# One column product moved from TensorE to VectorE, filler multiplications in TensorE's waits, and a power table moved behind the first norm

## The chip, the cores and the metric

The kernel runs on one core of one Trainium2 chip. A core has four engines that matter here, each with its own instruction stream: TensorE (PE, matrix products, with its weight loads listed as PEld), VectorE (DVE), ScalarE (ACT) and the queue that issues DMAs (SP). They meet through semaphores. The metric is the device time of one execution in microseconds (us).

## The reference

Two layers of a diffusion block work on 256 context tokens and 256 latent tokens of width 1024.

```
silu(c) @ w_mod + b_mod      -> six vectors per layer: shift, scale, gate for two norms
a = rmsnorm(h, g) * (1 + scale) + shift
token mixer:   w_in -> Fourier branch, S5 scan branch, gates -> w_out
channel mixer: layer 0  silu(t @ w_gate) * (t @ w_up) @ w_down          (2816 hidden)
               layer 1  router, top 2 of 8 experts, each a SwiGLU of 3584
h = h + gate * branch
```

The product with `w_mod` is of two vectors only: the latent condition and the context condition. `w_mod` of both layers is 1024 x 12288, cut into 24 tiles of 1024 x 512 (2 MB each in fp32).

## The kernel before, in words

All activations lie transposed: 128 partitions by 8 blocks `k` of the width by 512 tokens. Weights stream through three ring slots of 2 MB (`ring`), in the order of the list `stream`: tile number n goes to slot n % 3 and its load waits on SP until the tile that was there three places earlier has had its last use. A load that waits holds up all loads listed behind it.

**Modulation tiles.** For each `w_mod` tile t, `mod_sums(t)` on TensorE multiplies the eight 128 x 512 blocks of the tile by eight columns each of `silu4`, four at a time in four column groups of the array, and sums them into bank 2. After four tiles ScalarE copies the bank (`mod_rows`) and `mod_turn` turns the rows to columns. Tiles 0 to 3 are needed by the first norm, 12 to 23 by the end of layer 0's channel mixer: they are interleaved there, one after each of the FFN tiles 1 to 12.

**The FFN of layer 0** has 19 weight tiles in four stretches: gate/up tiles 0 to 5, down tiles 6 to 9, gate/up tiles 10 to 14, down tiles 15 to 18. Every product is split in high and low parts: ScalarE makes the high part of a weight tile (`weights_high`, into `FWH`, two buffers), VectorE the low part (`weights_low`, into `ringl`), and TensorE adds high x high, high x low, low x high (`split_product`, lines L1722, L1726, L1729). VectorE also multiplies gate by up (`hid`, L1462) and makes `hidl` (L1340); ScalarE makes `hidh`. A gate/up tile gives two hidden blocks m, of 4 split products together.

**The norms.** `sums` on TensorE (L1738) adds the squares, ScalarE takes the root, VectorE the reciprocal, `inverse_rows` (L1748) spreads the result, VectorE multiplies (`norm`, L1305, 16 instructions), ScalarE adds the shift (`shift`), and only then the next product begins, one block k after the other. There are four such norms in the two layers; the last one is followed by the router: logits (L2057), transposes (L2062), ranks (L2068 to L2072), and the first gather of tokens for the experts (L2088).

**Before the first norm** VectorE computes the poles of the S5 branch (`poles`), their powers (`powers(0)`, L1162 to L1176), and then takes the modulation columns and gains (`mod_columns(0)`, `norm_gain`). After the norm come `tables(0)` and `in_powers(0, k)`, whose results TensorE transposes (`turn`, L1680) for the products "E" (L1918); those need `pack` too, which goes from the product `u` (L1829) through DRAM.

Of the kernel before, what the change touches and what calls it, by code (L numbers as in the profile page):

```python
# [58 lines left out]
FFN_MOD = 12  # L59
ITS = 2 * MB  # L60
# [48 lines left out]
def program(nc, a, out, bps, cks, gds, uds, yds):  # L109

    top = ExitStack()
    with top:
# [16 lines left out]
        epst = sb(top, "epst", [P, 1])  # L129
        L8 = sb(top, "L8", [P, 3, 32])  # L130
# [24 lines left out]
        mod_rows_done = sem("mod_rows_done")  # L155
        mod_rows_taken = sem("mod_rows_taken")
# [140 lines left out]
        for i, key in enumerate(ffn_tiles):  # L297
            stream += [key] + (mods(FFN_MOD + i - 1) if 0 < i <= ADA_TILES - FFN_MOD else [])
# [6 lines left out]
        stream_at = {k: i for i, k in enumerate(stream)}  # L305

# [123 lines left out]
        aTh = sb(ffn, "aTh", [P, KD, NT], F32R)  # L430
        ffn.close()
# [123 lines left out]
        def _(sp):  # L555
            sp.dma_start(silu_c[:], a["cT"]).then_inc(cond_in, 16)
            sp.dma_start(con[:, 0:C_FIRST], a["con"][:, 0:C_FIRST]).then_inc(con_in, 16)
            def ring_load(key):
# [18 lines left out]
                if n >= RING:  # L577
                    before = stream[n - RING]
                    if before[0] == "mod":
# [5 lines left out]
                sp.dma_start(ring[n % RING][:, 0:src.shape[-1]], src).then_inc(landed[n % RING], 16)  # L585
# [89 lines left out]
        def _(act):  # L675
# [118 lines left out]
            def weights_high(i):  # L794
# [6 lines left out]
                act.wait_ge(landed[n_ % RING], 16 * (n_ // RING + 1))  # L801
                w_ = tile_src(split_tiles[i]).shape[-1]
                nc.scalar.activation(FWH[i % 2][:, 0:w_], ring[n_ % RING][:, 0:w_], ACT.Copy).then_inc(w_high, 1)  # L803

            def out_weights_high(i):

                n_ = stream_at[out_tiles[i]]
                act.wait_ge(landed[n_ % RING], 16 * (n_ // RING + 1))
                nc.scalar.activation(OH0[:] if i == 0 else OHs[:, 1, :], ring[n_ % RING][:], ACT.Copy).then_inc(w_high, 1)
# [22 lines left out]
            for l in range(DEPTH):  # L832
# [101 lines left out]
                if l == 0:  # L934
                    ahead = 2
                    for part, size in enumerate(PARTS):
                        m0 = part * PARTS[0]
                        for m in range(m0, m0 + size):
# [5 lines left out]
                            if m % 2:  # L944
# [3 lines left out]
                                if 3 <= ahead < ADA_TILES - FFN_MOD + 3:  # L948
                                    mod_rows(FFN_MOD + ahead - 3)
                                ahead += 1  # L950
                        for t in range(4):
                            if ahead < len(split_tiles) - 1:
                                weights_high(ahead)
                            if 3 <= ahead < ADA_TILES - FFN_MOD + 3:
                                mod_rows(FFN_MOD + ahead - 3)
# [91 lines left out]
        def _(dve):  # L1047
# [9 lines left out]
            link(V.memset(epst[:], EPS))  # L1057

# [219 lines left out]

            def norm_gain(l, n_):
# [44 lines left out]
            def weights_low(i):  # L1324

                s_, w_ = stream_at[split_tiles[i]] % RING, tile_src(split_tiles[i]).shape[-1]
# [4 lines left out]
            def out_weights_low(i):  # L1331

                s_ = stream_at[out_tiles[i]] % RING
# [22 lines left out]
            for l in range(DEPTH):  # L1356
                t0 = CTX * l
                n_ = NT - t0
                if l == 0:
                    invert(0, 0)  # L1360
                    poles()
                    powers(0)
# [89 lines left out]
                if l == 0:  # L1452
# [3 lines left out]
                    ahead = 2  # L1456
                    for part, size in enumerate(PARTS):
                        m0 = part * PARTS[0]
                        for m in range(m0, m0 + size):
# [5 lines left out]
                            if m % 2:  # L1465
                                if m == m0 + size - 1:
                                    hidden_low(m, m0)
                                weights_low(ahead)
                                ahead += 1
                        for m in range(8):  # L1470
                            residual(("down" + str(part), l, m), l, m, 40, 0, part == 1)
                            if m % 2:
                                if ahead < len(split_tiles) - 1:
                                    weights_low(ahead)
                                ahead += 1
# [165 lines left out]
        def _(pe):  # L1641
            mm = nc.tensor.matmul
            def mod_sums(t):
# [4 lines left out]
                else:  # L1648
                    n = stream_at[("mod", 0, t)]
                    pe.wait_ge(landed[n % RING], 16 * (n // RING + 1))  # L1650
                    wv = ring[n % RING][:].rearrange("p (k c) -> p k c", k=KD)
# [6 lines left out]
                last.then_inc(mod_rows_done, 1)  # L1658

# [41 lines left out]
            def slot(key):  # L1701

                n = stream_at[key]
                pe.wait_ge(landed[n % RING], 16 * (n // RING + 1))
                return ring[n % RING]
# [604 lines left out]
```

## Time and profile before

| | us |
|---|---|
| median of 3 runs | 2082.3 (2082.17 to 2084.13) |
| the profiled execution, its own time | 2080.58 |
| its span, first to last instruction | 2078.8 |
| PE busy in the span | 2018.0 (97%) |
| DVE busy | 1399.3 (67%) |
| ACT busy | 939.7 (45%) |
| mean granted TensorE clock | 0.986 |

The time is the span and about 2 us around it. A busy TensorE is not one at its peak: the granted clock says at which of its two levels, 1.2 or 2.4 GHz, it ran; 1.00 is the upper.

### The profile page before, as it was taken

To read this page: it belongs to the slowest core of one execution; us is meant where nothing else is said; L and a number is where in the kernel's file an instruction comes from. 1 tells how busy PE (TensorE), PEld (TensorE's weight loads), DVE (VectorE), ACT (ScalarE), POOL (GpSimd) and SP (SyncE) were. 2 spreads that over 40 slices of the span, in tenths; PEclk is the share of its full clock that TensorE was granted. 3 is DMA by queue.
4 is the path that set the end of the run, shared out by engine and by line. 5 is a ranking of instruction groups with operands and counts; after the bars stand their busy time and mean duration, and the time that the engine had idled before them with its cause. 6 is when DMAs were issued, how large, how long until landed. Compare 5 with 4: busy or idle time off the path is not lost.

```text
span 2078.8 us, 24688 instructions
## 1 busy us (share of the span) xinstructions
PE 2018.0 (97%) x10138; PEld 1532.8 (74%) x10138; DVE 1399.3 (67%) x1873; ACT 939.7 (45%) x859; POOL 0.2 (0%) x4
## 2 busy tenths in 40 slices
PE   5999999999999999999989999999999999999998
PEld 2546464457777778789878888888888888888886
DVE  7687324662223233564468898888989889898987
ACT  2302112122211221411337767777776767677775
POOL 0000000000000000000000000000000000000000
PEclk8999999999999999999989999999999999999999
DMA  9326595233455432288339999899998999999994
GB/s 401 90 99 215 149 265 194 100 111 122 162 195 196 183 125 91 106 227 200 137 132 384 371 352 377 329 370 369 359 376 326 370 360 371 350 347 370 357 371 175
DMA packets 83841, 529.30 MB, mean 255 GB/s; under 512 B 23056, under 2 KB 49552, under 8 KB 52752
## 3 DMA queue, kind: packets, MB, share of 16 engines
q1 hardware_dynamic: 62976, 508.65, 66.1%
q10 hardware_dynamic: 20752, 19.05, 2.7%
q8 instruction: 83, 1.36, 0.3%
q14 instruction: 30, 0.25, 0.0%
HBM read 509.39 MB, written 18.28 MB: 254 GB/s over the span
## 4 chain that ended last, share of the span: by engine, by line
PE 94%; DVE 3%; DMA 1%; ACT 1%; SPq 1%; issue 0%; ACTq 0%; DVEq 0%
PE ps L1713 19%; PE ps L2174 15%; PE ps L2159 14%; PE ps L2160 14%; PE ps L1722 6%; PE ps L1729 6%; PE ps L1726 6%; PE ps L1656 2%; PE ps L1979 1%; PE ps L1829 1%; PE ps L2105 1%; DMA ring<-in_w_mod 1%; PE ps L1918 1%; PE ps L1987 1%; PE ps L1796 1%; DVE WL L1538 1%
## 5 line engine op out<-in xcount | busy, mean ns | idle before, releaser
L1538 DVE TENSOR_TENSOR WL<-mring,WH 128x2048 fp32r<-128x2048 f32 x336 | 755.1, 2287 | 105.1 <-ACT WH L973 104.9
L973 ACT ACTIVATE WH<-mring 128x2048 fp32r<-128x2048 f32 x336 | 626.1, 1913 | 138.0 <-PE ps L2174 112.4
L2159 PE MATMUL ps<-WH,XGh 128*128 128x512 f32 x896 | 355.0, 396 | 2.4 <-ACT WH L973 2.4
L2160 PE MATMUL ps<-WH,XGl 128*128 128x512 f32 x896 | 350.6, 391 | 0.0
L2174 PE MATMUL ps<-WL,XGh 128*128 128x512 f32 x896 | 221.6, 389 | 0.0
L1328 DVE TENSOR_TENSOR ringl<-ring,FWH 128x4096 fp32r<-128x4096 f32 (+2 forms) x21 | 82.2, 3916 | 187.9 <-ACT FWH L803 187.9
L2159 PEld LDWEIGHTS ps<-WH,XGh 128*128 128x128 f32 x896 | 168.9, 188 | 36.6 <-issue 2.5
L1713 PE MATMUL ps<-aT,ring 128*128 128x512 f32 (+1 forms) x576 | 195.1, 499 | 0.0
L2160 PEld LDWEIGHTS ps<-WH,XGl 128*128 128x128 f32 x896 | 169.0, 189 | 33.9
L2174 PEld LDWEIGHTS ps<-WL,XGh 128*128 128x128 f32 x896 | 168.2, 188 | 34.9
L803 ACT ACTIVATE FWH<-ring 128x4096 fp32r<-128x4096 f32 (+2 forms) x21 | 67.8, 3231 | 275.2 <-DMA ring<-in_ffn_gu 144.3
L2159 PE MATMUL ps<-WH,hTh 128*128 128x512 f32 x448 | 175.9, 393 | 0.0
L2160 PE MATMUL ps<-WH,hTl 128*128 128x512 f32 x448 | 174.6, 390 | 0.0
L1713 PEld LDWEIGHTS ps<-aT,ring 128*128 128x128 f32 x576 | 108.6, 190 | 81.6 <-issue 74.9
L2174 PE MATMUL ps<-WL,hTh 128*128 128x512 f32 x448 | 110.7, 389 | 0.0
L2159 PEld LDWEIGHTS ps<-WH,hTh 128*128 128x128 f32 x448 | 84.2, 188 | 17.1
L2160 PEld LDWEIGHTS ps<-WH,hTl 128*128 128x128 f32 x448 | 84.2, 188 | 17.1
L2174 PEld LDWEIGHTS ps<-WL,hTh 128*128 128x128 f32 x448 | 83.9, 188 | 17.3
L1713 PE MATMUL ps<-pack,ring 128*128 128x512 f32 (+1 forms) x256 | 84.1, 488 | 0.0
L1726 PE MATMUL ps<-aTl,FWH 128*128 128x512 f32 x320 | 81.2, 394 | 0.0
L1729 PE MATMUL ps<-aTh,ringl 128*128 128x512 f32 x320 | 81.0, 396 | 0.0
L1722 PE MATMUL ps<-aTh,FWH 128*128 128x512 f32 x320 | 80.9, 395 | 0.0
(312 smaller groups left out, 2234.7 us busy)
## 6 DMA issues: line engine op xcount, KB each, us to landing
mring<-in_moe_gate SPq DMA_DIRECT2D x56, 2048.0 KB, 9.5
mring<-in_moe_up SPq DMA_DIRECT2D x56, 2048.0 KB, 9.6
mring<-in_moe_down SPq DMA_DIRECT2D x56, 2048.0 KB, 9.4
ring<-in_w_mod SPq DMA_DIRECT2D x23, 2048.0 KB, 8.3
ring<-in_w_in SPq DMA_DIRECT2D x11, 2048.0 KB, 10.7
ring<-in_ffn_gu SPq DMA_DIRECT2D x11, 2048.0 KB, 11.0
ring<-cks SPq DMA_DIRECT2D x4, 2048.0 KB, 12.4
ring<-in_w_out SPq DMA_DIRECT2D x4, 2048.0 KB, 8.4
```

The costliest lines, as they stand in the source:

```text
L803: nc.scalar.activation(FWH[i % 2][:, 0:w_], ring[n_ % RING][:, 0:w_], ACT.Copy).then_inc(w_high, 1)
L973: nc.scalar.activation(WH[buf][:, o], mring[t % MRING][:, o], ACT.Copy).then_inc(high_done, 1)
L1328: V.tensor_tensor(ringl[s_][:, 0:w_], ring[s_][:, 0:w_], FWH[i % 2][:, 0:w_].bitcast(F32), ALU.subtract).then_inc(w_low, 1)
L1538: V.tensor_tensor(WL[buf][:, o], mring[t % MRING][:, o], WH[buf][:, o].bitcast(F32), ALU.subtract).then_inc(low_done, 1)
L1656: last = mm(ps[g:g + 8, 2, :], silu4[:, k, t % 4, :], wv[:, k, :], start=(t % 4 == 0 and k < 4), stop=(t % 4 == 3 and k >= 4), skip_group_ ...
L1713: last = mm(bank[:, 0:cols], w, x, start=(k == 0), stop=(k == len(pairs) - 1))
L1722: mm(bank, wh[:, k, :], xh[:, k, :], start=(k == 0), stop=False)
L1726: mm(bank, wh[:, k, :], xl[:, k, :], start=False, stop=False)
L1729: last = mm(bank, wl[:, k, :], xh[:, k, :], start=False, stop=(k == n - 1))
L2159: mm(out_, ah, WH[buf][:, o:o + 512], start=(first and q == 0), stop=False)
L2160: mm(out_, al, WH[buf][:, o:o + 512], start=False, stop=False)
L2174: last = mm(out_, ah, WL[buf][:, o:o + 512], start=False, stop=(final and q == len(pairs) - 1))
```

## The change

Four things change.

- **Modulation tiles 12 to 23.** VectorE multiplies each of the eight blocks of a tile by the condition of each of the two vectors and adds them up (`mod_add`: 16 instructions of 128 x 512 a tile, into `acc`). What is left to TensorE is to add over the 128 partitions: `mod_pair` does it for two tiles at once, with four multiplications by a column of ones (`pick`). The pairs stand behind the first hidden or output block of FFN tiles 2, 4, 6, 11, 13 and 15.
- **The ring in the FFN.** FFN tiles 0 to 14 alternate between two slots, the modulation tiles all use the third; its next load waits until `mod_add` is through the tile before (`mod_step`).
- **VectorE's order in the FFN.** `weights_low` of the next tile comes behind the first hidden block of a tile instead of the second, half of `mod_add` behind each hidden block. In the first down stretch tile 18 of `w_mod` is spread over four output blocks.
- **Fillers.** `keep_on(bank, n)` multiplies the identity by 256 columns of constants n times into a bank that nobody reads. It stands at the four norms, in the router and before the first gather.
- **`powers(0)`** moves from before the first norm to behind it.

```diff
+MOD_TILE = (0, 1, 2, 3, 4, 5, 7, 10, 11, 12, 13, 14)
+MOD_BEHIND = (1, 2, 3, 4, 5, 6, 7, 10, 12, 13, 14, 15)
+PAIR_TILE = (2, 4, 6, 11, 13, 15)
+ROWS_TILE = (4, 11, 15)
...
-            stream += [key] + (mods(FFN_MOD + i - 1) if 0 < i <= ADA_TILES - FFN_MOD else [])
+            stream += [key] + (mods(FFN_MOD + MOD_BEHIND.index(i)) if i in MOD_BEHIND else [])
...
+            if i < first:
+                slot = i % RING
+            elif key[0] == "mod":
+                slot = (first + 2) % RING
+            elif key in ffn_tiles[0:15]:
+                slot = (first + ffn_tiles.index(key) % 2) % RING
+            else:
+                n_ = i - stream_at[ffn_tiles[15]]
+                slot = (first + (1, 0, 2)[(n_ - (n_ > 0)) % 3]) % RING
...
+                    if before[0] == "mod" and before[2] >= FFN_MOD:
+                        sp.wait_ge(mod_step, 2 * KD * (before[2] - FFN_MOD + 1))
...
+            def mod_add(i, blocks):
+                if i not in MOD_TILE:
+                    return
+                t = FFN_MOD + MOD_TILE.index(i)
+                n = stream_at[("mod", 0, t)]
+                wv_ = ring[slot_at[n]][:].rearrange("p (k c) -> p k c", k=KD)
+                if blocks[0] == 0:
+                    dve.wait_ge(landed[slot_at[n]], 16 * use_at[n])
+                    if t >= FFN_MOD + 3:
+                        dve.wait_ge(mod_rows_done, (t - 3) // 2 * 2 + 2)
+                done = 2 * KD * (t - FFN_MOD)
+                for k in blocks:
+                    for v in range(2):
+                        sum_ = acc[:, t % 3, v, :]
+                        if k == 0:
+                            ins = V.tensor_scalar(sum_, wv_[:, k, :], silu4[:, k, 0, v:v + 1], None, ALU.mult)
+                        else:
+                            dve.wait_ge(mod_step, done + 2 * k + v - 1)
+                            ins = V.scalar_tensor_tensor(sum_, wv_[:, k, :], silu4[:, k, 0, v:v + 1], sum_,
+                                                         ALU.mult, ALU.add)
+                        ins.then_inc(mod_step, 1)
...
-                    powers(0)
                     dve.wait_ge(vectors_in, 2 * 16)
                     mod_columns(0)
                     norm_gain(0, 0)
...
                     dve.wait_ge(inputs_in, 4 * 16)
+                    powers(0)
                     tables(0)
...
+                    mod_add(0, range(KD))
...
+                            if m == m0 + size - 1:
+                                hidden_low(m, m0)
+                            if m % 2 == 0 and tile:
+                                weights_low(tile + 1)
+                            if tile:
+                                mod_add(tile, range(4 * (m % 2), 4 * (m % 2) + 4))
+                            tile += m % 2
                         for m in range(8):
                             residual(("down" + str(part), l, m), l, m, 40, 0, part == 1)
-                            if m % 2:
-                                if ahead < len(split_tiles) - 1:
-                                    weights_low(ahead)
-                                ahead += 1
+                            if m % 2 == 0:
+                                weights_low(tile + 1)
+                            if part == 0 and m in (2, 3, 4, 5):
+                                mod_add(7, range(2 * m - 4, 2 * m - 2))
+                            tile += m % 2
...
+            def mod_pair(t):
+                pe.wait_ge(mod_step, 2 * KD * (t - FFN_MOD + 1))
+                pe.wait_ge(mod_rows_taken, t // 4)
+                for i in (t - 1, t):
+                    for v in range(2):
+                        g, r = 32 * (2 * (i % 2) + v), 2 * (i % 4) + v
+                        last = mm(ps[g:g + 8, 2, :], pick[:, 7 - r:15 - r], acc[:, i % 3, v, :],
+                                  start=(i % 4 < 2), stop=(i % 4 >= 2), skip_group_check=True)
+                last.then_inc(mod_rows_done, 2)
...
+            def keep_on(bank, n):
+                for _ in range(n):
+                    mm(bank[:, 0:256], ident, con[:, 0:256], start=True, stop=True)
...
             sums(0, 0)
-            for t in range(2, 4):
-                mod_sums(t)
+            mod_sums(2)
+            idle_bank = bank_for(pe, ("u", 0, 0))
+            keep_on(idle_bank, 8)
+            mod_sums(3)
+            keep_on(idle_bank, 1)
             mod_turn(3)
             inverse_rows(0, 0)
+            keep_on(idle_bank, 5)
...
                     sums(l, 0)
+                    keep_on(bank_for(pe, ("u", 1, 0)), 3)
                     inverse_rows(l, 0)
+                    keep_on(place(("u", 1, 0))[0], 4)
...
                 sums(l, 1)
+                keep_on(idle_bank, 3)
                 inverse_rows(l, 1)
+                keep_on(idle_bank, 2 if l else 4)
...
+                                if m == 0 and i_ in PAIR_TILE:
+                                    mod_pair(FFN_MOD + 2 * PAIR_TILE.index(i_) + 1)
...
-                        if 1 < i_ <= ADA_TILES - FFN_MOD + 1:
-                            mod_turn(FFN_MOD + i_ - 2)
-                        if 0 < i_ <= ADA_TILES - FFN_MOD:
-                            mod_sums(FFN_MOD + i_ - 1)
+                        if i_ - 1 in ROWS_TILE:
+                            mod_turn(FFN_MOD + 4 * ROWS_TILE.index(i_ - 1) + 3)
...
+            keep_on(idle_bank, 5)
             pe.wait_ge(sel_ready, 1)
...
             mm(ps[:, 7, 32:40], ones, sel[:, 1, :], start=False, stop=True).then_inc(rank_done, 1)
+            keep_on(idle_bank, 3)
             pe.wait_ge(ftok_low, 4)
```

## Rows read from the trace of the kernel before

**Rows 1.** The page's chain that ended last, shares of the span by engine.

```profile
PE 94%; DVE 3%; DMA 1%; ACT 1%; SPq 1%; issue 0%; ACTq 0%; DVEq 0%
```

**Rows 2.** FFN in order of time: start, duration, engine, line; tiles 2, 3, 14, 15.

```profile
488.68 4.42 DVE L1328 TENSOR_TENSOR ringl<-ring,FWH 128x4096 fp32r<-128x4096 f32 x1 [9.79 <-ACT FWH L803]
...
500.67 2.11 PE L1722 MATMUL ps<-aTh,FWH 128*128 128x512 f32 x8
...
524.97 2.11 PE L1722 MATMUL ps<-aTh,FWH 128*128 128x512 f32 x8
...
769.38 2.10 PE L1722 MATMUL ps<-aTh,FWH 128*128 128x512 f32 x8
...
791.73 2.45 PE L1722 MATMUL ps<-hidh,FWH 128*128 128x512 f32 x10
```

**Rows 3.** Start to first norm in order of time: modulation tiles 2 and 3, rows, powers, norm.

```profile
4.92 0.45 SPq L566 DMA_DIRECT2D GR<-in_w_in  x1
...
25.29 1.89 PE L1656 MATMUL ps<-ring,silu 128*8 128x512 f32 x16
...
31.06 3.60 PE L1656 MATMUL ps<-GR,silu 128*8 128x512 f32 x16 [3.88 <-DMA GR<-in_w_mod]
...
34.99 0.20 DVE L1171 COPY zt<-lam 128x64 f32<-128x64 f32 x1
...
35.38 1.88 PE L1669 MATMUL ps<-con,mrow 128*128 128x8 f32 x8 [0.72 <-ACT mrow L703]
...
37.11 2.05 PE L1748 MATMUL ps<-rms,con 128*128 128x128 f32 x8
...
38.80 0.18 DVE L1273 TENSOR_TENSOR modv<-ps,bmod 128x32 f32<-128x32 f32 x1
...
39.44 6.36 DVE L1305 SCALAR_TENSOR_TENSOR aT<-hT,nsc,ps 128x256 f32<-128x256 f32 x16
...
41.40 30.63 PE L1829 MATMUL ps<-aT,GR 128*128 128x512 f32 x64 [2.23 <-ACT aT L823]
...
90.39 9.23 PE L1918 MATMUL ps<-pack,GR 128*64 128x64 f32 x256 [2.52 <-DMA pack<-uds]
```

**Rows 4.** Stretches: length, busy by engine (instructions), granted clock, DMA share, GB/s.

```profile
31.00:41.00 10.00, 7.39 (x32) 3.92 (x32) 9.14 (x43) 1.25 (x3) 0.00 (x0) 0.50 1.03 424
...
854.00:860.00 6.00, 6.00 (x16) 4.66 (x15) 4.46 (x13) 6.00 (x16) 0.00 (x0) 0.53 0.01 3
...
1060.00:1068.50 8.50, 8.20 (x47) 7.80 (x46) 2.56 (x12) 3.97 (x10) 0.00 (x0) 0.56 1.01 430
...
1075.00:1079.00 4.00, 4.00 (x22) 3.99 (x22) 1.90 (x7) 1.18 (x2) 0.00 (x0) 0.61 0.00 0
```

**Rows 5.** VectorE by line and shape: count, busy us, mean ns.

```profile
L1429 DVE TENSOR_TENSOR GR<-GR,aT 128x512 f32<-128x512 f32 x8 | 8.4, 1052 | 0.3
...
L1212 DVE SCALAR_TENSOR_TENSOR CW<-rms,CW 128x512 f32<-128x512 f32 x12 | 8.2, 684 | 0.0
```

**Rows 6.** DMA issues, 440 to 850 us and first 60: KB each, median us to landing.

```profile
ring<-in_w_mod SPq DMA_DIRECT2D x12, 2048.0 KB, 8.1
ring<-in_ffn_gu SPq DMA_DIRECT2D x9, 2048.0 KB, 11.1
...
GR<-in_w_in SPq DMA_DIRECT2D x1, 2048.0 KB, 31.0
```

**Rows 7.** The chain in order of time: 64 matmuls of 512 columns.

```profile
108.52 27.66 PE ps L1713 x64
```

**Rows 8.** First products behind two norms, a 256-column fp32 stage, the ranks.

```profile
452.74 9.12 PE L1841 MATMUL ps<-aTh,FWH 128*128 128x512 f32 x32 [2.00 <-ACT aTh L823]
...
853.52 10.43 PE L1796 MATMUL ps<-aTh,FWH 128*128 128x512 f32 x32 [2.00 <-ACT aTh L823]
...
890.82 3.61 PE L1713 MATMUL ps<-con,uF 128*128 128x256 f32 x16
...
1070.65 0.60 PE L2068 MATMUL ps<-sel,con 128*128 128x8 f32 x2 [2.45 <-DVE sel L1495]
```

More of the change, by code:

```diff
@@ L305, in program @@
         stream_at = {k: i for i, k in enumerate(stream)}
+        slot_at, use_at, before_at = [], [], []
+        first = stream_at[ffn_tiles[0]]
+        for i, key in enumerate(stream):
+            if i < first:
[7 more added lines that the diff above has]
+                slot = (first + (1, 0, 2)[(n_ - (n_ > 0)) % 3]) % RING
+            same = [j for j in range(i) if slot_at[j] == slot]
+            slot_at.append(slot)
+            use_at.append(len(same) + 1)
+            before_at.append(same[-1] if same else None)
         last_use = {}
@@ L576, in ring_load @@
                         sp.wait_ge(cw_stored[b], reads_stored(key[1], 4 * key[2] + 3, b))
-                if n >= RING:
-                    before = stream[n - RING]
-                    if before[0] == "mod":
+                if before_at[n] is not None:
+                    before = stream[before_at[n]]
+                    if before[0] == "mod" and before[2] >= FFN_MOD:
+                        sp.wait_ge(mod_step, 2 * KD * (before[2] - FFN_MOD + 1))
+                    elif before[0] == "mod":
                         sp.wait_ge(mod_rows_done, before[2] + 1)
@@ L1057, in _ @@
             link(V.memset(epst[:], EPS))
+            link(V.memset(pick[:], 0.0))
+            link(V.memset(pick[:, 7:8], 1.0))
             link(V.memset(silu4[:], 0.0))
@@ L1455, in _ @@
                     dve.wait_ge(g_stored, 16 * 4)
-                    ahead = 2
+                    tile = 0
+                    mod_add(0, range(KD))
                     for part, size in enumerate(PARTS):
@@ L1764, in split_outputs @@
                 highs = [v.rearrange("p (k c) -> p k c", k=KD) for v in (OH0[:], OHs[:, 1, :])]
-                lows_ = [ringl[stream_at[out_tiles[h]] % RING][:].rearrange("p (k c) -> p k c", k=KD) for h in range(2)]
+                lows_ = [ringl[slot_at[stream_at[out_tiles[h]]]][:].rearrange("p (k c) -> p k c", k=KD) for h in range(2)]
                 for h in range(2):
@@ L2025, in _ @@
                 sums(l, 1)
+                if l == 0:
+                    idle_bank = bank_for(pe, ("gate", 0, 1))
+                else:
+                    taken(pe, ("out", 1, 5))
+                    idle_bank = ps[:, 5, :]
+                keep_on(idle_bank, 3)
                 inverse_rows(l, 1)
+                keep_on(idle_bank, 2 if l else 4)
                 if l == 0:
@@ L2031, in _ @@
                         w_ = tile_src(ffn_tiles[i_]).shape[-1]
-                        low = ringl[stream_at[ffn_tiles[i_]] % RING][:, 0:w_]
+                        low = ringl[slot_at[stream_at[ffn_tiles[i_]]]][:, 0:w_]
                         if i_ == 0:
@@ L2047, in _ @@
                                               part * PARTS[0] if t + m == 0 else None, i_ + 1)
-                        if 1 < i_ <= ADA_TILES - FFN_MOD + 1:
-                            mod_turn(FFN_MOD + i_ - 2)
-                        if 0 < i_ <= ADA_TILES - FFN_MOD:
-                            mod_sums(FFN_MOD + i_ - 1)
+                                if m == 0 and i_ in PAIR_TILE:
+                                    mod_pair(FFN_MOD + 2 * PAIR_TILE.index(i_) + 1)
+                        if i_ - 1 in ROWS_TILE:
+                            mod_turn(FFN_MOD + 4 * ROWS_TILE.index(i_ - 1) + 3)
             for k in range(KD):
```

42 lines of the change are left out of this document (20 added, 22 removed).

## The prediction

> **What bounds the kernel now.** I read the chain that ended last first: TensorE holds 94% of it [rows 1], so what counts is what goes out of TensorE's stream, what slows its clock, and what makes it wait. Then the FFN of layer 0 in order of time, for the price of a modulation tile: gate/up tile 2, with one behind it, lasts from 500.67 to 524.97, which is 24.30 us; tile 14, with none, from 769.38 to 791.73, which is 22.35 us [rows 2]. A modulation tile costs TensorE 24.30 - 22.35 = 1.95 us, and it is in the chain, since nothing else ended a wait there. Then the stretches by granted clock: behind the norms and in the router TensorE runs at the lower level, 1.2 GHz, or near it (0.50 to 0.61 [rows 4]), each time after a while with little work. Last the stretch before the first norm, where TensorE's and VectorE's streams meet: the last inverse rows end at 37.11 + 2.05 = 39.16, VectorE is through with powers and gains at 39.44 [rows 3]. They are 0.3 us apart, so neither alone can be made faster to any use.
>
> **The modulation tiles on TensorE.** Twelve times 1.95 = 23.4 us go. A pair adds one round of four concurrent multiplications of 512 columns where a tile had two rounds in 1.89 us [rows 3]: 0.95, with 0.06 as the change of product costs now (1.95 - 1.89), 1.0 us. Six pairs: 6.0. Left: 17.4 us, if nothing waits.
>
> **The same work on VectorE.** The trace has an instruction of this form, size and type: a scalar_tensor_tensor of 128 x 512 lasts 684 ns [rows 5]. I take it for all 16 of a tile: 10.9 us, 5.5 for half. (The farthest row of this size is L1429 with 1052 ns, on a reversed and strided pattern [rows 5]; mod_add reads rows in order, so 684 is nearer. That is the upper bound, 16.8 us a tile.) Beside it, VectorE has in a gate/up tile 4.42 for the low part [rows 2] and four instructions of 512 columns, gate times up and the low hidden part twice, 2.7 at the same 684 ns. Sum 18.0 of 22.35 us: it fits, and ends up in the order below. At 1052 ns it is 24.0, which is 1.6 us a tile too long.
>
> **The order on VectorE.** Where the new wait stands is mod_pair, and TensorE's whole stream is queued behind it. Before, the low part of tile 2 starts at 488.68 [rows 2], which is 12.3 us into tile 1 if that lasted 24.3 as well (500.67 - 24.3 = 476.4); the load before it starts with the tile, so I keep 12.3. Now a hidden product and its low part go first (1.4), so it ends at 12.3 + 1.4 + 4.4 = 18.1 us, in time for the next tile. The first half of mod_add ends at 23.6, 1.2 us past the tile's end; the second hidden block's two instructions at 25.0, the second half at 30.5, which is 8.1 us into the next tile. The pair stands behind that tile's first hidden block, at 22.35 / 2 = 11.2: margin 3.1 us. At tile 15, a down tile, the first block is only 30 matmuls at 22.35 / 96 = 0.233, or 7.0 us, so TensorE waits 1.0 there. At tile 6, also a down tile, 36 matmuls make 8.4: no wait. I take 1.0 off: 16.4 us.
>
> **The third slot.** The load of the next modulation tile starts only when mod_add is through. A 2 MB load takes 8.1 us when none is ahead of it and 11.1 when one is [rows 6]. The loop is load 8.1, twice 5.5, 1.4 between them: 20.5 of 22.35 us. With 11.1 it is 23.5, and 1.1 us a tile is late. The FFN load starts at the tile's start and the modulation load 8 us later, so I take 8.1.
>
> **The first norm.** Behind modulation tile 2 (25.29 + 1.89 = 27.2, at full speed) TensorE now does eight fillers instead of nothing. A filler is 256 columns of fp32; 16 instructions of that size took 3.61 us at the upper level [rows 8], two to a product, so 0.45 us; at 1.2 GHz twice that. Eight end at 30.8, before tile 3 lands at 31.06. If the clock holds, tile 3 takes 1.89 instead of 3.60 and ends at 32.95; the copy of its rows needs the 0.7 us of before (34.66 to 35.38), the turn half of 1.88, the inverse rows half of 2.05 [rows 3]: 32.95 + 0.72 + 0.94 + 1.03 = 35.7. VectorE, without the powers (34.99 to 38.80, 3.8 us), has gains at 34.99 + 0.64 = 35.6. The norm starts at 35.7 instead of 39.44: 3.7 us. For the norm's start each of the two edits alone would give 0.3 or nothing. The five fillers end at 35.7 + 2.2 = 37.9, the first block is ready 1.96 us behind the norm's start (39.44 to 41.40 [rows 3]), at 37.7: -0.2. Then 64 matmuls take 27.66 [rows 7] instead of 30.63 [rows 3], at full clock: 3.0. Together 6.5 us. Their weights were issued at 4.92 and take 31.0 us [rows 3, 6], so they are there at 35.9.
>
> The powers now lie between norm and tables. VectorE leaves the norm 3.7 us earlier and spends 3.8 on them, so the tables start where they did, and TensorE's side is 6.5 earlier. What hides it: the products E waited 2.52 us, and for `pack`, not for VectorE [rows 3]. The first five turned tables are built while `u` runs, the last three wait for TensorE's turns, which move with it. If this cover is gone, up to the 3.8 us are lost again.
>
> **The two norms in the middle.** 32 matmuls at 0.233 are 7.45; behind the norms they took 9.12 and 10.43 [rows 8], with the granted clock at 0.53 behind the later one [rows 4]. Three fillers fit behind the sums and four (1.8 us) into the 2.0 us wait that both rows show. Gains 1.65 and 3.0.
>
> **Router and gather.** TensorE is busy 8.20 of 8.5 us at 0.56 [rows 4]: at full clock the same work would take some 4.7, but the norm feeds it at 6.36 / 16 = 0.4 us a block [rows 3], so I take 3.0 of the 3.8. The gather at 0.61 over 4 us loses 1.6; ScalarE and VectorE stand in its loop, so I take 0.5. Bounds: nothing or 5.4. Together 3.5.
>
> Here a rule of the Trainium skill (TensorE: Matmul & The Clock Gate, Part 4: PE-mode transpose) speaks against the change: it says that transposes do not count as activity for the clock as products do, so that the full clock does not come on for them. The trace agrees so far: the router, half of it transposes, is 8.20 of 8.5 us busy and stays at 0.56 [rows 4]. What it would do here is the second rival.
>
> **Sum.** 16.4 + 6.5 + 1.65 + 3.0 + 3.5 = 31.0 us. The profiled execution took 2080.6, 1.7 below the median of the runs: 2049.6 for it, 2051 for the median. A change of under 0.2% (4 us) cannot be told from none here.
>
> **Rivals.**
> - *The router falls to 1.2 GHz under its fillers.* Five fillers at 0.9 are 4.5 us where the wait for `sel`, 2.45 [rows 8], is the room: the ranks come 2 us late, of which VectorE's other work hides part. The 3.5 are lost, and some 2 more: 2057. For it: that stretch is busy and slow already. Against: it came into it from a nearly idle norm, now it comes from fillers.
> - *The fillers hold the clock nowhere.* Then the first norm gives 0.3, the others nothing, and the fillers behind the inverse rows outlast their waits by 4.5 - 2.0 = 2.5 and twice 3.6 - 2.0 = 1.6, the router's by 2: -7.7. Left 16.4 + 0.3 - 7.7 = 9: 2073. Against: eight fillers back to back are dense work.
> - *The third slot or a late pair.* Loads of 11.1 us put the loop 1.1 late a tile; after three tiles the margin of 3.1 is gone. Some 8 us over eight tiles: 2059; at 1052 ns an instruction, 1.6 by eleven: 2069.
> - *VectorE becomes the bound: slower than before.* A gate/up tile takes VectorE 7.1 + 16x. The whole saving is gone when eleven tiles are 31 / 11 = 2.8 longer than 22.35, at x = 1.13 us an instruction. At twice 684 ns a tile is 29.0, 6.6 by 11 is 73: 2124. For it: VectorE's load in a tile goes from some 7 to 18 us. Against: twelve instructions of this very form at 684.
> - *No change:* the FFN is held by its weights' way (load, high part, low part) and what TensorE frees comes back as waits. Against: tile 14 ran in 22.35 with no wait.
>
> **Numbers.** Forecast 0.60; router 0.16; third slot or pair 0.10; no clock held 0.07; VectorE 0.04; none 0.03. The first four are faster: 0.93; same 0.03; slower 0.04. The forecast's own range is 2047 to 2056 (router and gather between 5.4 and nothing). The range reaches over the second case and most of the third, 2046 to 2066, and leaves out the last ones.
>
> **What would show it.** Right: gate/up tiles of 22.4 us with a pair in every second one a microsecond longer; no VectorE wait ahead of L1722 but at the first down block; a norm start near 35.7 and `u` in 27.7 us; the products behind the middle norms in 7.5; clock near 1.00 in the router. Wrong: TensorE idle before the pair's multiplications; VectorE waiting for modulation loads; fillers of 0.9 us, or a norm's first product that starts later behind its sums than before; E waiting for turned tables.

## The result and the profile after

The changed kernel takes 2071.05 us (median; 2065.52 to 2075.91), the kernel before 2082.65 (2082.17 to 2084.13): a ratio of 0.9942, with a 95% interval of 0.9917 to 0.9968. That is 11.6 us where 31 were forecast, outside the range of 2046 to 2066. The profiled execution took 2075.91, which is 4.7 less than that of before (2080.58). Line numbers in a row are those of the kernel that the row comes from.

**Up to layer 1's first products all came as forecast.** First the stretch of the first norm in order of time, to be read against [rows 3]; `L1820` are the fillers.

```profile
27.16 3.72 PE L1820 MATMUL ps<-con 128*128 128x256 f32 x16
...
31.00 1.91 PE L1710 MATMUL ps<-GR,silu 128*8 128x512 f32 x16
...
33.62 1.06 PE L1734 MATMUL ps<-con,mrow 128*128 128x8 f32 x8
...
34.53 1.14 PE L1813 MATMUL ps<-rms,con 128*128 128x128 f32 x8
...
35.79 6.36 DVE L1355 SCALAR_TENSOR_TENSOR aT<-hT,nsc,ps 128x256 f32<-128x256 f32 x16 [0.37 <-PE ps L1813]
...
37.75 27.70 PE L1903 MATMUL ps<-aT,GR 128*128 128x512 f32 x64
...
84.21 6.00 PE L1994 MATMUL ps<-pack,GR 128*64 128x64 f32 x156 [2.92 <-DMA pack<-uds]
```

Tile 3 takes 1.91 in place of 3.60 us, the norm starts at 35.79 (forecast: 35.7), the products E at 84.21 in place of 90.39. Then the FFN's time line with the first products behind the two middle norms, against [rows 2] and [rows 8]:

```profile
446.52 7.53 PE L1915 MATMUL ps<-aTh,FWH 128*128 128x512 f32 x32 [0.27 <-ACT aTh L848]
...
490.95 2.00 PE L1787 MATMUL ps<-aTh,FWH 128*128 128x512 f32 x8
...
502.18 1.04 PE L1721 MATMUL ps<-acc,pick 128*8 128x512 f32 x8
...
514.40 2.00 PE L1787 MATMUL ps<-aTh,FWH 128*128 128x512 f32 x8
...
772.30 1.04 PE L1721 MATMUL ps<-acc,pick 128*8 128x512 f32 x8 [0.70 <-DVE acc L1325]
...
829.26 7.54 PE L1870 MATMUL ps<-aTh,FWH 128*128 128x512 f32 x32 [0.27 <-ACT aTh L848]
```

A gate/up tile with a pair lasts 514.40 - 490.95 = 23.45 us, and the only pair that is waited for is the one at 772.30, 0.70 us. From one norm's first product to the next one's it is 829.26 - 446.52 = 382.74, before 853.52 - 452.74 = 400.78 [rows 8]. At 829.26 the kernel is 24.3 us ahead, and the product there is 2.9 shorter (7.54 for 10.43 [rows 8]). So 27.2 us are won; the forecast has 27.6 for the same terms (how much of that is this pair of executions stands below, under the first norm).

**Then 25 us are lost in layer 1's token mixer.** There the products E prepare the inputs of a scan, VectorE runs the scan as 64 steps that depend on each other, and the products Y multiply its result `H`. E and Y in order of time; `[...]` is the wait ahead of the row and what ended it.

```profile
869.33 3.95 PE L1994 MATMUL ps<-pack,ring 128*64 128x64 f32 x128 [2.06 <-DMA pack<-uds]
...
875.47 5.47 PE L1994 MATMUL ps<-pack,ring 128*64 128x64 f32 x128 [2.19 <-DMA ring<-bps]
...
944.40 11.48 PE L2055 MATMUL ps<-H,ring 64*128 64x64 f32 x128 [1.10 <-DVE H L1448]
955.81 7.09 PE L2063 MATMUL ps<-pack,GR 128*128 128x64 f32 x32
962.83 13.92 PE L2055 MATMUL ps<-H,ring 64*128 64x64 f32 x128
```

The same Y in the chain of the kernel before, with the piece behind it:

```profile
966.14 7.34 PE ps L1979 x128
973.48 3.71 PE ps L1987 x32
977.19 7.33 PE ps L1979 x127
984.52 3.72 PE ps L1987 x32
988.24 41.51 PE ps L1713 x192
```

and in that of the changed kernel:

```profile
983.76 43.70 PE ps L1778 x192
```

Before, Y lasts 988.24 - 966.14 = 22.1 us; now 983.76 - 944.40 = 39.4, and the piece behind it 43.7 in place of 41.5. The windows say why; the column behind the five engines is the granted clock.

```profile
830.00:836.00 6.00, 6.00 (x28) 4.91 (x27) 4.44 (x12) 6.00 (x16) 0.00 (x0) 1.00 0.00 0
...
955.00:985.00 30.00, 30.00 (x205) 29.38 (x204) 0.00 (x0) 2.33 (x5) 0.00 (x0) 0.50 0.29 88
...
1058.00:1064.00 6.00, 6.00 (x53) 5.82 (x52) 3.01 (x16) 4.68 (x11) 0.00 (x0) 1.00 1.01 429
```

Behind the middle norm and in the router the clock now is 1.00 (0.53 and 0.56 [rows 4]), as meant. But Y runs at 0.50, that is 1.2 GHz, though TensorE is busy through the whole window; before it ran at 1.00. What precedes it is a wait of 1.10 us for VectorE's scan. Before there was none: TensorE came at 966.1, the scan had ended at 965.2. First and last instruction of the scan, before and now:

```profile
904.82 0.23 DVE L1393 TENSOR_TENSOR sc<-H,L 128x64 f32<-128x64 f32 x1 [0.24 <-DVE H L1380]
...
964.97 0.23 DVE L1398 TENSOR_TENSOR H<-sc 128x64 f32 x1
```

```profile
882.00 0.22 DVE L1443 TENSOR_TENSOR sc<-H,L 128x64 f32<-128x64 f32 x1 [0.24 <-DVE H L1430]
...
944.03 0.23 DVE L1448 TENSOR_TENSOR H<-sc 128x64 f32 x1
```

From the end of E to its arrival at Y TensorE takes 62.3 us in both kernels; it is the scan that is longer, 62.3 us (882.00 to 944.26) where it took 60.4 (904.82 to 965.20). The page's chain runs through it now, to be read against [rows 1]:

```profile
PE 89%; DVE 5%; DMA 3%; ACT 1%; issue 1%; SPq 1%; DVEq 0%; ACTq 0%
```

The balance of this execution: won 27.2, and 2.4 between the last norm and the end; lost 17.3 + 2.2 in Y and behind it, 1.1 in the wait, 4.4 in and around E. Leaves 4.6, measured 4.7.

### The profile page after: what moved, and what is told of

It reads as the page before. It is cut to its first block, busy times and chain, and to the rows that moved or that the text cites. A ratio compares the mean times of both kernels' runs of the same rounds, so it can differ in the third digit from the quotient of the medians.

```text
span 2074.1 us, 24771 instructions
## 1 busy us (share of the span) xinstructions
PE 2023.0 (98%) x10076; PEld 1552.9 (75%) x10076; DVE 1520.0 (73%) x2067; ACT 939.5 (45%) x859; POOL 0.2 (0%) x4
## 4 chain that ended last, share of the span: by engine, by line
PE 89%; DVE 5%; DMA 3%; ACT 1%; issue 1%; SPq 1%; DVEq 0%; ACTq 0%
PE ps L1778 16%; PE ps L2261 14%; PE ps L2246 14%; PE ps L2247 14%; PE ps L1787 5%; PE ps L1794 5%; PE ps L1791 5%; PE ps L2055 2%; DMA GR<-in_w_mod 1%; PE ps L1903 1%; PE ps L2192 1%; PE ps L2063 1%; DVE WL L1592 1%; SPq L616 1%; DVE sc L1446 1%
## 5 line engine op out<-in xcount | busy, mean ns | idle before, releaser
L1325 DVE SCALAR_TENSOR_TENSOR acc<-ring,silu,acc 128x512 f32<-128x512 f32 x168 | 113.3, 744 | 0.0
L2261 PEld LDWEIGHTS ps<-WL,hTh 128*128 128x128 f32 x448 | 83.9, 188 | 17.3
L1398 DVE SCALAR_TENSOR_TENSOR hT<-ps,modv,hT 128x256 f32<-128x256 f32 x56 | 24.9, 479 | 81.2 <-PE ps L1794 52.8
```

Of the source, the lines that this page charges most:

```text
L1325: ins = V.scalar_tensor_tensor(sum_, wv_[:, k, :], silu4[:, k, 0, v:v + 1], sum_, ALU.mult, ALU.add)
L2261: last = mm(out_, ah, WL[buf][:, o:o + 512], start=False, stop=(final and q == len(pairs) - 1))
```

## The experiments

Times are medians, with the lowest and highest run and their number; ratios are to the kernel before, run beside it. All 62 runs of the kernel before lie between 2078.2 and 2086.1.

**1. Fillers in front of layer 1's Y (y_fill).**

```
 if mh == 0:
+    if l:
+        keep_on(bank_for(pe, ("Y", 1, 1, 0)), 3)
     pe.wait_ge(scan_step, 4 * NCH * (l + 1))
```

> The changed kernel with three fillers more, into a free bank, in front of layer 1's products Y (the wait for the scan, 1.1 us in the trace). If it is this short wait that lets the clock fall, the four stages of Y take 22 us instead of 39.4, what follows starts warm, and the time is about 2051 to 2053. If the clock falls there for another reason (the gaps in stage E, the small products of Y themselves, chance), it stays at 2066 to 2076.

Measured: 2053.26 (2050.89 to 2069.02, 5 runs), ratio 0.9893 (0.9853 to 0.9933). Its Y, by the time line:

```profile
938.84 1.46 PE L1820 MATMUL ps<-con 128*128 128x256 f32 x6
940.23 7.40 PE L2057 MATMUL ps<-H,ring 64*128 64x64 f32 x128
...
951.27 7.41 PE L2057 MATMUL ps<-H,ring 64*128 64x64 f32 x128
```

Three fillers in the wait, and Y is at 7.40 again. Two of the five runs are still at 2069; these two have no trace; experiment 5 has two traces of kernels built on this one.

**2. The wait alone, in the kernel before (before_late).** VectorE gets some 2 us of idle instructions ahead of layer 1's scan.

```
 taken(dve, ("E", l, 3, 1))
+if l:
+    for _ in range(2):
+        link(V.memset(tmp[:], 0.0))
+        link(V.tensor_tensor(tmp[:], tmp[:], tmp[:], ALU.subtract))
```

> The kernel before, with four dummy VectorE instructions (some 2.2 us) ahead of layer 1's scan, so that TensorE waits some 1.3 us in front of Y, where it did not wait. If a short wait there lets the clock fall: Y at 1.2 GHz, about 2100. If not: 1.3 us more than before, 2084.

Measured: 2103.58 (2082.12 to 2105.87, 10 runs), ratio 1.0083 (1.0053 to 1.0113). Eight runs lie at 2099.9 or more, two at 2082: a delay of 2 us costs 18 to 24 or next to nothing.

```profile
967.64 11.67 PE L1983 MATMUL ps<-H,ring 64*128 64x64 f32 x128 [1.96 <-DVE H L1402]
...
986.26 13.92 PE L1983 MATMUL ps<-H,ring 64*128 64x64 f32 x128
```

**3. The two halves of the change (mod_only, fill_only).** mod_only is the changed kernel with `for _ in range(0)` in `keep_on` and `powers(0)` back ahead of the norm; fill_only is the kernel before with all the fillers and `powers(0)` behind the norm.

> The changed kernel without any filler and with the power table back in front of the first norm: the modulation tiles on VectorE alone. If the scan of layer 1 is late because VectorE's stream ahead of it is longer, and its wait lets the clock fall, Y is slow here too: 2082.5 - 16.4 + 19.5, about 2086. If the fillers are what upsets the clock, Y is at full speed: about 2066.

> The kernel before with all fillers and the power table moved, the modulation tiles left on TensorE. By the first theory the scan is on time as in the kernel before and Y runs at full clock: 2082.5 - 6.5 - 1.65 - 3.0 - 3.1, about 2068. If the fillers upset the clock in Y: about 2088.

Measured: mod_only 2067.61 (2061.91 to 2086.64, 10 runs), ratio 0.9943 (0.9916 to 0.9969); fill_only 2069.34 (2067.81 to 2084.05, 10 runs), ratio 0.9949 (0.9932 to 0.9967). Both spread in groups: mod_only has seven runs at 2062 to 2072 (median 2067.3) and three at 2083 to 2087, fill_only nine at 2068 to 2074 (median 2069.0) and one at 2084. Against 2081.75 beside them, the lower groups win 14.4 and 12.7 us, together 27; each half alone loses it again in some of its runs. The profiled run of mod_only (2086.02) is one of its three long ones: a wait of 1.09 us for the scan, then Y at 11.42 and 13.92. The profiled run of fill_only (2070.91) is one of the nine, with no wait and Y at 7.40.

**4. The wait taken away at its source (scan_flat).** `UN = 8` becomes `UN = NCH if l else 8`: layer 1's scan is written out, with no loop.

> The changed kernel, with layer 1's scan written out as 64 steps in place of 8 rounds of a loop with 8 steps each; nothing is filled in at Y. Late-scan theory (TensorE falls to 1.2 GHz in Y because it waits 1.1 us there for the last scan step): without the loop's ends the scan takes 64 x 0.90 = 57.6 us in place of 62.3, TensorE no longer waits at Y, Y takes 22.1 us in place of 39.4 and the median is 2050 to 2053. Rival (the level in Y is set by what came before the wait, such as the lower clock in E, and the wait is only beside it): Y stays at 39 us and the median at 2069 to 2072 with no wait in front of Y. If long steps come back at other places of the longer code, the scan stays above 61 us and the run says nothing on Y.

Measured: 2066.51 (2054.59 to 2072.20, 5 runs), ratio 0.9924 (0.9899 to 0.9948). In the profiled run (2054.59) the scan takes 50.5 us (from 879.60 to 930.1), less than the 57.6 expected, since a step now is 0.79 us and not 0.90. Y starts with no wait and runs in 7.41. So this place is settled; but the other runs are longer by 4 to 18 us, and the wait cannot be why.

**5. More fillers, the powers, and the scan's place (y6_e_fill, y_pow, scan_pad).** y6_e_fill: six fillers at Y and `keep_on(..., 4)` ahead of E's waits for `pack` and `bps`. y_pow and scan_pad start from y_fill: the first with `powers(0)` back ahead of the norm, the second with eight `link(V.memset(H[:, 0], 0.0))` behind E's fourth group.

> The changed kernel with six fillers ahead of Y's wait (three did before) and four each ahead of the two waits in layer 1's products E. Late-scan theory: the runs of the version with three fillers that took 2069 are those where the wait was longer than the fillers; with six no run is above 2056, and the two E waits at the full clock give 1 to 1.5 us back: median 2050 to 2053. Rival (fillers only lower the chance, and the level in Y is decided by something that they don't reach): again some of the runs near 2069.

> The version with three fillers at Y, with the power table back ahead of the first norm. By the forecast's first-norm term neither edit alone moves the norm's start by more than 0.3 us: it starts at 39.1 to 39.5 in place of 35.8, and the products u behind it lose 3.6 us, with a time near 2056. Rival (TensorE alone sets the norm's start): 35.8 again, and no more than 0.5 us lost.

> The version with three fillers at Y, with eight small memsets of VectorE, each with its wait, between E's fourth and fifth product groups in layer 1, where VectorE stands idle; the scan's instructions lie eight instructions further along in VectorE's program. Position theory (the scan's steps of 1.02 and 1.39 us come from where its loop lies in the program): the longer steps move to another place of the loop or go, and the scan is not 62.3 us. Rival (they come from other work beside the scan): the fourth and eighth steps stay at 1.02 and 1.39 us and the scan at 62.3.

Measured: y6_e_fill 2068.14 (2059.20 to 2069.73, 4 runs), ratio 0.9934 (0.9918 to 0.9951); my expectation of no run above 2056 was wrong. y_pow 2072.23 and scan_pad 2069.35, one run each. These two traces show the second place. In both, layer 1's Y runs at 7.40, and layer 0's does not; y_pow:

```profile
266.80 7.03 PE L2057 MATMUL ps<-H,ring 64*128 64x64 f32 x121 [1.00 <-ACT BWs L756]
274.34 0.69 PE L2057 MATMUL ps<-H,ring 64*128 64x64 f32 x7 [0.52 <-issue]
274.97 7.09 PE L2065 MATMUL ps<-pack,GR 128*128 128x64 f32 x32
281.99 13.92 PE L2057 MATMUL ps<-H,ring 64*128 64x64 f32 x128
```

Behind the 121st of 128 products there is a pause of 0.52 us (0.78 in scan_pad) that is "issue": the engine waited for nothing that the profile shows. Behind it all runs at half the speed. The kernel before has no such pause there: its first 128 products go through in 7.40.

On the powers: TensorE's inverse rows end at 34.31 + 1.14 = 35.45 in y_pow, and the norm starts at 37.81, behind powers and gains. That is 2.0 us later than in the changed kernel (35.79), where 3.3 to 3.7 were expected. On the scan: it takes 61.3 us in scan_pad. Elsewhere its length does not vary: 62.25 or 62.26 in the nine traces with the modulation half and the loop, 60.37 to 60.39 in the four traces without that half. Eight instructions further along, the steps of 1.02 us in the middle of each round of the loop are gone, those of 1.39 at its end stay (1.30 before). Moving the loop by eight instructions so takes 1.0 of the 1.9 us; that the other 0.9 come from its place too is not shown.

**6. The pause moved (before_shift, y_wide, flat_wide), and the router (no_router).** before_shift puts fourteen short matmuls between tiles 2 and 3 of the kernel before:

```
+for _ in range(14):
+    mm(bank_for(pe, ("u", 0, 0))[:, 0:8], ident, con[:, 0:8], start=True, stop=True)
```

y_wide is y_fill with fillers of 512 columns and about half as many, seven in place of fourteen ahead of layer 0's Y. flat_wide has those fillers, the scan written out and two fillers in each of E's waits. no_router is y_fill without `keep_on(idle_bank, 5)` and `keep_on(idle_bank, 3)` in the router.

> The kernel before, with fourteen matmuls of eight columns (the count of fillers ahead of the first norm, without their work) in the wait between modulation tiles 2 and 3, and nothing else. Fetch theory (the fillers push TensorE's program along by fourteen matmuls, so that a pause in its own issue falls behind the 121st of the first 128 products Y of layer 0, and behind the pause the clock may fall): the profile shows a pause of 0.3 to 0.8 us there that the kernel before does not have, and some runs take 2095 or more, the others 2080 to 2085. Rival (the fall comes of the fillers' work or of the earlier start, and not of the place in the program): no pause there and every run between 2078 and 2086.

> The version with three fillers at Y, with fillers of 512 columns and about half as many: seven in place of fourteen ahead of Y of layer 0. Fetch theory: the pause falls seven matmuls later, among the products with pack, which are twice as long each, and is not seen; Y of layer 0 keeps 15 us per pair of banks in every run, no run is above 2057 and the median is 2050 to 2054. Rival: some runs near 2068 as before.

> The changed kernel with the wide fillers, layer 1's scan written out, and two wide fillers in each of the two waits of E in layer 1; none at Y. The scan takes 50.6 us and Y does not wait; E's second half runs in 4.0 in place of 5.5 us. Fetch theory: every run between 2047 and 2054. Rival: some runs near 2068.

> The version with three fillers at Y, without the five fillers ahead of the selection's wait and the three behind the ranks. By the forecast's router term the clock in the router falls back to between 0.5 and 0.7, ranks and gather come 2 to 3.5 us later behind the sums (before: 16.3 us from the sums' start to the ranks, changed kernel 13.2). Rival (the fillers of the norm ahead of it are what holds the router's clock): 13 to 14 us, the clock near 1.00 through the transposes, and nothing lost but the gather's 0.5 us.

Measured: before_shift 2082.32 (2077.24 to 2098.75, 11 runs), ratio 1.0000 (0.9983 to 1.0017). Ten runs are like the kernel before, one is 16 us longer, which none of the 62 is; its profiled run is one of the ten, with 7.69 in place of 7.40 for the first 128 products and no fall. That is in favour of the pause, and thin by itself. y_wide 2054.50 (2054.15 to 2056.32, 4 runs), ratio 0.9864 (0.9849 to 0.9879): no run at 2068, and layer 0's Y in 7.41 with no pause. flat_wide 2052.72 (2051.21 to 2065.63, 5 runs), ratio 0.9868 (0.9844 to 0.9893): one run of the five is long, and no trace shows where.

no_router took 2053.68, and its clock falls to 1.2 GHz within the router:

```profile
1036.00:1042.00 6.00, 5.97 (x41) 5.57 (x41) 1.75 (x9) 3.13 (x8) 0.00 (x0) 0.69 1.00 429
1042.00:1048.00 6.00, 2.31 (x10) 2.21 (x10) 5.55 (x23) 2.37 (x4) 0.00 (x0) 0.50 0.74 315
```

From the last norm's sums to the ranks it is 14.6 us there, between what was expected by the forecast's term (15.2 or more) and by the rival (13 to 14); to the gather it is 18.7, in y_fill with the router's fillers 17.25, before 20.3. To the end of the span it is 1022.1, 1021.7 and 1024.4. But this does not price the router's fillers: the clock falls at 1038.3, among the transposes, and the first filler that was left out stood behind them. In flat_y (experiment 7), which has the router's fillers, it falls at the same place:

```profile
1039.78 0.46 PE L2146 MATMUL ps<-con,aT 128*128 128x128 f32 x2
1040.03 0.86 PE L2141 MATMUL ps<-wrt,aT 128*128 128x8 f32 x4
1040.74 0.67 PE L2146 MATMUL ps<-con,aT 128*128 128x128 f32 x2
...
1043.55 4.38 PE L1820 MATMUL ps<-con 128*128 128x512 f32 x6
```

**7. What the changed kernel's runs are made of (after_again, after_shift, flat_y).** after_again is the changed kernel once more. after_shift is the changed kernel with the wide fillers alone. flat_y is after_shift with layer 1's scan written out.

> The changed kernel once more, unchanged, for a second trace of it. Two-places theory: one of the two Y stages runs at 1.2 GHz, layer 0's (28 us behind the pause in place of 15) or layer 1's (39.4 in place of 22.1), and whichever it is accounts for the time above 2052. Rival (a third place): both Y stages at the full clock and a time above 2060.

> The changed kernel with the wide fillers and nothing filled in at Y or E: the pause no longer falls in Y of layer 0, the wait in front of Y of layer 1 stays. Two-places theory: two groups of runs, 2051 to 2056 where layer 1's Y holds the clock and 2068 to 2076 where it falls, most of them in the second. Rival (layer 0's Y was what cost the time in the changed kernel's runs): all runs at 2051 to 2056.

> The last one with layer 1's scan written out, so that TensorE finds it done at Y; no fillers in E. Two-places theory: neither pause nor wait in a Y stage, every run at 2050 to 2056. Rival (the wait in E, which the version with fillers in E does not have, lowers the clock that Y starts from): part of the runs near 2070.

Measured: after_again 2091.25, longer than the kernel before, and both places have fallen:

```profile
265.44 7.03 PE L2055 MATMUL ps<-H,ring 64*128 64x64 f32 x121 [1.00 <-ACT BWs L756]
273.53 1.02 PE L2055 MATMUL ps<-H,ring 64*128 64x64 f32 x7 [1.06 <-issue]
...
281.50 13.92 PE L2055 MATMUL ps<-H,ring 64*128 64x64 f32 x128
...
960.37 11.43 PE L2055 MATMUL ps<-H,ring 64*128 64x64 f32 x128 [1.09 <-DVE H L1448]
...
978.75 13.92 PE L2055 MATMUL ps<-H,ring 64*128 64x64 f32 x128
```

Layer 0's Y takes 302.23 - 265.44 = 36.8 us there, 22.0 before (293.16 - 271.16), layer 1's 39.1 (999.48 - 960.37). The windows put the clock at 0.50 in both, with TensorE busy throughout:

```profile
275.00:302.00 27.00, 27.00 (x190) 26.77 (x190) 0.00 (x0) 1.08 (x2) 0.00 (x0) 0.50 0.51 178
...
972.00:999.00 27.00, 27.00 (x190) 26.77 (x191) 0.00 (x0) 0.77 (x2) 0.00 (x0) 0.50 0.32 98
```

after_shift 2052.57 (2050.53 to 2071.89, 5 runs), ratio 0.9883 (0.9848 to 0.9917): two groups as expected, but four of five runs are in the lower one, where I had expected most in the upper. Its profiled run (2050.53) has the same wait and no fall:

```profile
941.91 7.40 PE L2054 MATMUL ps<-H,ring 64*128 64x64 f32 x128 [1.08 <-DVE H L1448]
```

flat_y 2054.03 (2052.14 to 2056.53, 4 runs), ratio 0.9860 (0.9845 to 0.9876): neither wait nor pause, no long run. With y_wide it is the version to keep: 1.4% faster than the kernel before, where the change as made gives 0.6% in its first four runs and is 0.4% slower in after_again.

## Why the prediction was wrong, point by point

**Modulation tiles, pairs and the order on VectorE: right.** Forecast 16.4. Measured 400.78 - 382.74 = 18.0 for the stretch, of which 1.6 is the shorter product behind the norm: 16.4. The size below it was off: the instruction takes 743 ns and not 684, the first of a sum 481; they overlap a little, and half a tile, eight instructions, takes 5.4 us (from 766.85 to 772.24), forecast 5.5.

```profile
L1325 DVE SCALAR_TENSOR_TENSOR acc<-ring,silu,acc x168: 741/743/751, 462.5 to 771.5; 128x512 f32<-128x512 f32 x168
```

The wait at tile 15 was 0.7 (forecast 1.0), and it was the only one. The third slot and VectorE as the bound did not come.

**First norm: right in size here, and partly by luck.** 6.2 of 6.5 at the products E. But E starts at 83.4 to 86.3 in the twelve traces that have both edits, at 89.2 to 90.4 in the four with neither: some 5 us as a rule. The prediction took the kernel before's trace as fixed, and there the clock was low already in modulation tile 1 (3.42 us; 1.90 in mod_only), which put VectorE 1.6 us behind. In mod_only, with no fillers and the powers in front, tile 3 takes 1.90 and the norm starts at 37.83; in y_pow, with the fillers, at 37.81. So behind the powers the fillers do nothing for the norm's start, as predicted, and moving the powers gives 2.0 of the 3.65 us. What the fillers bring in every trace that has them is `u` in 27.6 to 27.7 us; without, it took 29.5 to 30.7. The powers moved without fillers were not run.

**Middle norms: right.** 9.12 - 7.53 = 1.6 and 10.43 - 7.54 = 2.9, forecast 1.65 and 3.0.

**Router and gather: right in this trace, but not certain.** 3.1 us up to the gather and 3.9 up to the first product of the experts, forecast 3.5; 2.4 to the end, since more of the expert products run at the lower level now (twelve of the first sixteen take 0.63 us, before seven). The rival of the router that falls under its fillers did not come here, but it did in three of the twelve traces with fillers in the router (fill_only, scan_flat, flat_y). All twelve enter the router at the full clock and do the same work for 5 us up to its first filler; in these three the clock falls within it. The fillers behind then take 4.1 to 4.4 us, the rival's 4.5, and the ranks come 2.6 to 3.0 us later than where the clock held. From the last norm's sums to the end it is 1018.5 to 1022.1 us in the nine, 1022.8 to 1023.5 in the three. The kernel before, too, enters the router at the full clock (1.00 from 1059.5 to 1061) and falls behind that (0.50 from 1061.5 to 1067.5): the 0.56 that the prediction reads as one level is a mean over both. The rule on transposes of the Trainium skill (TensorE: Matmul & The Clock Gate, Part 4: PE-mode transpose), by which they do not count as activity in the same way, is borne out in part: among transposes and short products the clock fell in some executions, and in nine of twelve it lasted through 5 us of them.

**The range.** The forecast's own range of 2047 to 2056 does not come out of its terms: 5.4 us for router and gather give 2049, nothing gives 2054.5.

**The step that failed is the sum.** "16.4 + 6.5 + 1.65 + 3.0 + 3.5 = 31.0 us" takes every stage that the change does not touch as one that only starts earlier, and every added instruction as one that costs only where it stands. I read the low clock where the kernel before already showed it [rows 4] and gave prices to those places alone; the stages that ran at the full clock I took as safe, and I priced no loss there. Two terms were missing, both in the products Y.

The first is in layer 1, and comes with the modulation half. Before, TensorE came to Y 0.9 us after the scan had ended. TensorE's own way from E to Y did not change, but the scan became 1.9 us longer: its loop now lies behind some 200 more instructions in VectorE's program, and scan_pad shows that its steps change with where it lies (mod_only has the wait of 1.09, fill_only a scan of 60.4 and no wait). So 0.9 us of cover turned into 1.1 us of wait. What that can cost is not 1.1 but some 20 us. Shown by y_fill (cover put back, Y at 7.40), scan_flat and flat_y (wait removed at its source), and before_late (wait added to the kernel before: eight of ten runs 18 us or more longer). That a wait of this length does not always bring the fall is shown by after_shift.

The second is in layer 0, and comes with the fillers. Ten traces are of kernels with fourteen more matmuls ahead of this Y, and seven of them have a pause behind the 121st product: about 0.3 us in three (7.69 in place of 7.40, no fall), 0.52 to 1.06 in four, of which three fell and one did not (fill_only, 0.52). The seven traces with seven more matmuls (y_wide, flat_wide, after_shift, flat_y) or none (the kernel before, before_late, mod_only) have no pause and no fall there. So the fall goes with a pause of 0.5 us or more; that the pause brings it is not shown beyond this and before_shift's one long run. That the pause is a load of program code is argued, not shown: the profile names no releaser for it. A DMA queue of the kind "instruction" moves one packet between 270 and 276 us in y_pow, but also in the kernel before, which has no pause there.

Of the changed kernel and the kernels built on it (mod_only apart), eight profiled executions have neither fall, and took 2050.5 to 2059.2, around the forecast's 2051; with layer 1's alone it is 2075.9, with layer 0's alone 2069.4 and 2072.2 (in y_pow the powers cost some more), with both 2091.3. So the terms that the forecast did price come out where nothing falls, and the median of 2071 tells which runs fell. The forecast's list of what would make it wrong had late products and E's tables, but nothing on where added instructions push the program behind them; and the rival at 2073 (fillers hold the clock nowhere) is near the time by accident only: at the first three norms the fillers held the clock in all thirteen traces that have them (first products behind the middle norms in 7.50 to 7.54).

The Trainium skill has a rule that bears on it (TensorE: Matmul & The Clock Gate, Part 1: The HAM clock gate, under HAM oscillation): where groups of products are shorter than the waits for transfers between them, the clock falls again at every wait, and such work is best kept in one piece. The waits of its example are of some 3 to 5 us. The traces go further: the fall came behind a single wait of 1.1 us in the changed kernel, and not behind the same wait in after_shift. They add that the low level can outlast the wait: 27.0 of 27.0 us busy at 0.50 (after_again).

**What stays open.** Why the same wait brings the fall in some runs only, and the same router too; what flat_wide's run at 2065.6 is; how the three runs of the changed kernel at 2065.5 to 2071.7 that have no trace divide between the two places; and E's 4.4 us, which come of two waits for transfers of 2.1 and 2.2 us and 1.5 us more for products at the lower level, where before there was one pause of 1.45.

## What to carry to other kernels

Added instructions cost where they stand, and once more where they push the program behind them: look there for stages of many small products that run at the full clock, and ask for each what margin it has (how long before the engine came had its inputs been ready?). With a microsecond of margin such a stage is to be priced with a possible fall of the clock over its whole length, 15 to 20 us here for 1 us of wait. Here few wide fillers did better than many narrow ones, since they push the program less. Put a filler where the margin is thin, and read several runs and more than one trace, of the kernel before as well, since a median over a stage with two levels hides both.

## What the runs showed of the hardware

The products Y (64 rows, 64 columns) keep whichever of the two levels they have: 7.40 us per 128 at 2.4 GHz, 13.9 at 1.2 GHz, over 26 us without a gap. A pause of 0.5 to 1.1 us inside such work, or a wait of 1.1 us ahead of it, was followed by the lower level in some executions and not in others (pause of 0.52: y_pow and fill_only; wait: the changed kernel and after_shift). In E of layer 1, a wait of 2.2 to 2.4 us for `bps` was followed by 5.5 us for 128 products in all six traces that have it; waits up to 1.5 were followed by 3.95 to 4.02 where no pause cut the products. Router work of 5 us in transposes and products of 8 columns, entered at the full clock, kept it in nine of twelve traces with the same fillers.

A step of the scan is four instructions of 64 columns in a chain: 0.90 us in a loop, with 0.4 to 0.5 more at the end of each round, and 0.79 written out, so that the same 64 steps take 60.4 to 62.3 us or 50.5.
